# Order of work in two output projections and in the first odd scores of a decoder trunk

### What does this kernel compute?

```python
def reference(x, mem, ...):                      # x is (1, 512, 1024), mem is (1, 256, 1024), all f32
    for i in range(2):                           # layer 0: gated linear attention (GLA), layer 1: convolution
        x = layer_norm(ALPHA * x + 0.5 * swiglu(x, ffn1_w_gu[i], ffn1_w_down[i]), ...)
        if i == 0:
            y, qm = gla_mix(x @ gla_w_in[0], ...); w_out = gla_w_out[0]
        else:
            y, qm = conv_mix(x @ conv_w_in[0], ...); w_out = conv_w_out[0]
        m = mem_attention(qm, mem, mem_w_kv[i])                  # (1, 512, 512)
        # the output projection: 1024 rows of y and 512 rows of memory attention
        x = layer_norm(ALPHA * x + jnp.concatenate([y, m], axis=-1) @ w_out, ...)
        x = layer_norm(ALPHA * x + 0.5 * swiglu(x, ffn2_w_gu[i], ffn2_w_down[i]), ...)
    return x
```

### What does the change do?

In `residual_out` the residual of the second pair now precedes VectorE's subtraction for chunk `n0 + 6`. In `out_halves` TensorE now computes the memory rows of both last pairs before the mixer's rows of the first of them; their waits go with them. In GLA two k-blocks of `gates_of_r` now stand between the even and the odd scores of the first head.

```diff
             def residual_out(ln, n0):
                 residual_pair(ln, 0, n0 + 3, 1.0, OUT_BANKS[0], scaled=(0,) if ln == LN_CONV_OUT else ())
+                residual_pair(ln, 1, n0 + 4, 1.0, OUT_BANKS[1])
                 split_lo(n0 + 6, 0)
-                residual_pair(ln, 1, n0 + 4, 1.0, OUT_BANKS[1])
...
-                        def memory_part(t):
+                        def memory_part(p, t):
...
                         if h == 0:
-                            pe.wait_ge(lo_ready, n0 + 5 + p)
-                            pe.wait_ge(y_evac, Y_BASE[ln] + 2 * p + 2)
-                            memory_part(0)
-                            memory_part(1)
+                            for ahead in range(2 if p == 0 else 0):
+                                pe.wait_ge(lo_ready, n0 + 5 + ahead)
+                                pe.wait_ge(y_evac, Y_BASE[ln] + 2 * ahead + 2)
+                                memory_part(ahead, 0)
+                                memory_part(ahead, 1)
                             pe.wait_ge(lo_ready, n0 + 7 + p)
...
                 if h:
                     pe.wait_ge(state_done, (TB - 1) * (h - 1) + 1)
                 else:
+                    gates_of_r(0, 2)
                     pe.wait_ge(pt_evac, 2 * HEADS)
...
             keys_and_att(0)
-            gates_of_r(0, 2)
             outputs(0, 3)
```

More of the change, by code:

```diff
@@ L2181, in out_halves @@
                             if h:
-                                memory_part(t)
+                                memory_part(p, t)
                             for k in range(B_K):
```

### What did one profiled run look like?

One profiled execution on the slowest core, in us unless ns is written; L12 is line 12 of the kernel. 1 busy time (PEld: TensorE's weight loads), 2 busy tenths in 40 slices (PEclk: granted clock), 3 DMA queues, 4 the chain that ended last, 5 costly groups with the idle time before them and its releaser, 6 DMA issues.

```text
span 2025.7 us, 33884 instructions
## 1 busy us (share of the span) xinstructions
PE 2007.7 (99%) x13253; PEld 1839.4 (91%) x13253; DVE 1355.1 (67%) x1851; ACT 811.9 (40%) x1165; POOL 816.3 (40%) x575
## 2 busy tenths in 40 slices
PE   9999999999999999999999999999999999999998
PEld 9899998888988999999899999989887799999887
DVE  4477774554425768887466888746899986777646
ACT  5433351263433354444234444423353434434422
POOL 1588830044423357880015877001100435887000
PEclk9999999999999999999999999999999999999999
DMA  7533332332212235453232545323544222332222
GB/s 253 208 125 124 124 130 91 113 102 67 84 32 73 96 103 164 147 166 107 92 103 94 166 145 166 107 95 101 187 125 177 83 97 92 104 104 93 86 96 99
DMA packets 227015, 239.10 MB, mean 118 GB/s; under 512 B 5935, under 2 KB 219309, under 8 KB 225132
## 3 DMA queue, kind: packets, MB, share of 16 engines
q1 hardware_dynamic: 225196, 234.63, 35.2%
q10 hardware_dynamic: 1728, 3.21, 0.5%
HBM read 215.80 MB, written 22.02 MB: 117 GB/s over the span
## 4 chain that ended last, share of the span: by engine, by line
PE 89%; DVE 4%; POOL 3%; ACT 2%; issue 2%; DMA 1%; DVEq 0%; SPq 0%; ACTq 0%; POOLq 0%
PE bank L1879 12%; PE bank L1881 12%; PE bank L1880 12%; PE bank L2015 11%; PE bank L2017 11%; PE bank L2016 11%; PE bank L1890 3%; PE bank L1891 3%; PE bank L1892 3%; PE bank L1969 1%; ACT whi L712 1%; DVE wlo L1191 1%; PE bank L1974 1%; PE bank L2339 1%; PE bank L2338 1%
## 5 line engine op out<-in xcount | busy, mean ns | idle before, releaser
L712 ACT CAST whi<-raw 128x2048 fp32r<-128x2048 f32 (+3 forms) x190 | 322.8, 1699 | 866.2 <-POOL scratch L596 435.0
L1191 DVE TENSOR_TENSOR wlo<-raw,whi 128x2048 fp32r<-128x2048 f32 (+2 forms) x164 | 360.9, 2200 | 232.9 <-ACT whi L712 232.7
L573 POOL TENSOR_TENSOR tiny<-tiny 128x2 f32<-128x2 f32 (+1 forms) x13 | 9.4, 726 | 567.1 <-DVE tiny L1471 567.1
L536 POOL TENSOR_TENSOR wlo<-raw,whi 128x256 fp32r<-128x256 f32 x128 | 101.5, 829 | 300.4 <-DVE wlo L1191 176.2
L592 POOL TENSOR_TENSOR raw<-raw 128x512 f32<-128x512 f32 x72 | 217.2, 3017 | 0.0
L1879 PE MATMUL bank<-h_hi,whi 128*128 128x512 f32 x528 | 207.1, 392 | 0.0
L1881 PE MATMUL bank<-h_hi,wlo 128*128 128x512 f32 x528 | 205.5, 389 | 0.0
L1880 PE MATMUL bank<-h_lo,whi 128*128 128x512 f32 x528 | 205.5, 389 | 0.0
L596 POOL TENSOR_TENSOR scratch<-raw,s 128x512 f32<-128x512 f32 x72 | 152.9, 2124 | 53.7 <-DVE ex_lo L1198 53.7
L2015 PE MATMUL bank<-t_hi,ex_hi 128*128 128x256 f32 x576 | 164.0, 285 | 1.5 <-DVE bank L1250 0.9
L2015 PE MATMUL bank<-t_hi,whi 128*128 128x256 f32 x576 | 163.7, 284 | 1.7 <-DVE bank L1258 1.7
(11 more groups left out here) (376 smaller groups left out, 5807.9 us busy)
## 6 DMA issues: line engine op xcount, KB each, us to landing
raw<-in_ffn_w_gu_dram SPq DMA_DIRECT2D x88, 1024.0 KB, 4.9
raw<-in_ffn_w_down_dram SPq DMA_DIRECT2D x32, 896.0 KB, 4.6
raw<-in_ffn_w_down_dram SPq DMA_DIRECT2D x32, 512.0 KB, 3.4
raw<-in_gla_w_in_dram SPq DMA_DIRECT2D x14, 1024.0 KB, 5.1
early_raw<-in_conv_w_in_dram SPq DMA_DIRECT2D x18, 512.0 KB, 4.2
lo_scratch<-early_lo SPq DMA_DIRECT2D x18, 512.0 KB, 3.3
diag_scratch<-diag_tmp SPq DMA_DIRECT2D x8, 1024.0 KB, 7.8
raw<-in_conv_w_in_dram SPq DMA_DIRECT2D x16, 512.0 KB, 5.1
```

The costliest lines, as they stand in the source:

```text
L536: last = nc.gpsimd.tensor_tensor(to[:, k, :], whole[:, k, :], high[:, k, :].bitcast(F32), ALU.subtract)
L712: nc.scalar.copy(whi[:, s, 0:kc, 0:width], raw[:, s, 0:kc, 0:width]).then_inc(hi_ready, 1)
L1191: nc.vector.tensor_tensor(wlo[:, s, 0:kc, 0:width], raw[:, s, 0:kc, 0:width], whi[:, s, 0:kc, 0:width].bitcast(F32), ALU.subtract).then_in ...
```

### What were the times without the change?

| what | before |
|---|---|
| median of the runs (lowest to highest) | 2028.52 us (2028.18 to 2030.37) |
| time of the profiled execution | 2027.72 us |
| its span in the trace | 2025.7 us |
| TensorE busy | 2007.7 us (99%) |
| VectorE, ScalarE, GpSimd busy | 67%, 40%, 40% |
| TensorE in the chain that ended last | 89% |
| granted TensorE clock, mean | 0.998 |

### Did it help?

The kernel needs nearly the same time, 0.29% more.

The changed kernel took 2034.68 us, the median of nine runs (2030.90 to 2037.56), against 2028.38 us for the kernel before on the same chips (2027.02 to 2030.37). The ratio is 1.0029, with a 95% interval of 1.0019 to 1.0040: slower by some 6 us. The profiled execution took 2035.54 us; its span is 2033.6 us, with a mean granted clock of 0.995.

A forecast was written before the change was run, and what follows sets the result against it. TensorE, 99% busy, was taken to bound the kernel. Plus 4.2 us in GLA, plus 4.1 us in the convolution layer and minus 1.2 us at the gates made about plus 7 us: 2035.5 us, range 2031 to 2039.

The forecast's parts named there:

- TensorE bounds the kernel, and only its waits can be won: Whole kernel: TensorE is 99% busy, so only its waits at three places, 2.5 us and 1.2 us, can be won.
- The gate blocks hide the 1.2 us ahead of the odd scores: GLA, before the first odd scores: the moved gate k-blocks should hide TensorE's 1.2 us wait.
- The wait for the residual moves ahead and grows to 3.4 us in GLA: GLA output projection: TensorE waits from 670.5 to about 673.9 for the second pair's residual, before the second memory part.
- Then 0.8 us of waiting for the subtraction and 1.8 us for GpSimd's split: GLA projection, after the second memory part: TensorE waits 0.8 us for VectorE's subtraction, then about 1.8 us for GpSimd.
- GpSimd's split takes between 5.57 us (VectorE idle) and 8.15 us (VectorE busy): GLA projection, following chunk's split: starting at 677.6 it ends between 683.2 and 685.8; TensorE wants it at 683.4.
- In the convolution layer VectorE and TensorE stand as in GLA, within a microsecond: Convolution layer's output projection: same engine positions as GLA, so some 5 us of waiting replace 0.7 us.
- Sum plus 4.2, plus 4.1, minus 1.2: Whole kernel: GLA projection plus 4.2, convolution projection plus 4.1, gates minus 1.2, about plus 7 us.
- The other side, all three waits gone for 2024.8 us: Both projections and gates: VectorE finishes the second pair early enough, minus 3.7 us; faster by over 0.2% had chance 0.06.

### Why was the prediction right?

The main cause of the loss is how the new orders of TensorE and VectorE meet in the two output projections. TensorE now needs the second pair's residual right behind one memory part of 2.9 us. VectorE's subtraction, which the next mixer's rows need, comes only after that residual, and GpSimd's split of the following chunk only after that subtraction. Before, the subtraction came first, and TensorE had 2.9 us of memory rows and 5.8 us of mixer's rows to cover the residual; only 1.83 us (GLA) and 0.63 us (convolution) were left to wait. After, the stretch from the first memory part to the last pair's mixer rows grew from 13.59 to 17.18 us in GLA and from 12.36 to 16.08 us in the convolution layer. Together with 1.6 us won at the gates this makes plus 5.7 us, and the medians differ by 6.3 us. Each new order alone costs more than the two together: with VectorE's order alone put back the kernel took 2042.65 us, with TensorE's alone 2041.64 us, and with both put back, so that the moved gate blocks alone were left of the change, 2026.68 us.

- *TensorE bounds the kernel, and only its waits can be won.* Right. It was 99% busy before and is so after.
- *The gate blocks hide the 1.2 us ahead of the odd scores.* Right. With this part alone the wait is gone from the trace, the stretch there is 1.6 us shorter, and the kernel took 2026.68 us against 2027.86 us, which the timing cannot tell from no change (0.9985 to 1.0004).
- *The wait for the residual moves ahead and grows to 3.4 us in GLA.* Right: 3.06 us. VectorE's operations took 0.69 us each in this stretch, as foreseen, with GpSimd idle. That what is waited for here depends on both orders was shown by undoing one at a time: with VectorE's order put back it was 7.57 us and the kernel took 2042.65 us; with TensorE's order put back the first mixer's rows waited 6.76 us for the subtraction, and the kernel took 2041.64 us.
- *Then 0.8 us of waiting for the subtraction and 1.8 us for GpSimd's split.* Right in its end, not in its steps. In the changed kernel there was no wait for the subtraction and only 0.72 us for GpSimd, because TensorE ran the second memory part at half its clock (granted 0.50 for 3.4 us) and so arrived later. With the wait filled by extra matmuls the clock there stayed at 1.00, and the two waits appeared as 0.47 and 1.75 us; the last pair's mixer rows started when GpSimd ended, as in the changed kernel, and the time was 2037.09 us, no shorter (about 1.7 us of it is a half-clock stretch that had moved behind the wait for GpSimd in GLA). The half clock is thus hidden behind GpSimd's split, and the sum, which was built on that split's end, held. The prediction had no fall of the clock in it; that this one cost nothing was luck.
- *GpSimd's split takes between 5.57 us (VectorE idle) and 8.15 us (VectorE busy).* Right: 7.44 us in both projections, partly beside VectorE. The Trainium skill ("SBUF — State Buffer", section "Who interferes with whom") says that a VectorE instruction with two SBUF inputs contends with a GpSimd instruction that reads SBUF, and one with at most one such input, outside the modes that use two ports, does not. The traces agree: the same residual scaling from two SBUF tiles took 0.69 us before GpSimd began and up to 1.22 us beside it, while the residual's read of a bank took 0.69 us beside GpSimd too.
- *In the convolution layer VectorE and TensorE stand as in GLA, within a microsecond.* Nearly. Before, the subtraction began 0.46 us after the first memory part in GLA and 0.77 us ahead of it in the convolution layer. These are 1.2 us, the difference between the waits of 1.83 and 0.63 us.
- *Sum plus 4.2, plus 4.1, minus 1.2.* A little large: plus 3.59, plus 3.72, minus 1.6. In GLA GpSimd's split ended about half a microsecond earlier than was assumed.
- *The other side, all three waits gone for 2024.8 us.* It would have needed VectorE's whole residual within the first memory part's 2.9 us; from the start of its scaling to the end of the second residual it took 5.6 us.

What stays open: the changed kernel's runs spread over 6.7 us, those of before over 3.4 us. The half-clock stretches, which differ in number and length between profiled executions, are about the right size for that (some 1.7 us lost in each 3.4 us that nothing hides), but where the stretches lay is known of single profiles alone, and no run tried to set those ahead of the changed places. The mean granted clock of every run agrees: the three runs of the changed kernel at 0.997 or 0.998 took 2030.90 to 2032.52 us, the six at 0.995 or 0.996 took 2034.61 to 2037.56 us.

### What carries over to other kernels?

When two engines feed a third, moving independent work to the front on the consumer helps only if what that work itself waits for is ready; here it swapped a wait that 8.7 us of matmuls nearly covered for one that 2.9 us had to cover. Follow the producer's order to its last user: a subtraction that began 6.8 us later in GLA, counted from the first memory part, also put back another engine's split behind it. A consumer slowed in a stretch where something else is still being made loses nothing there, so look for what ends last before blaming the clock. With the first wait filled the half clock stood behind the next wait in one of the two projections, and there it cost about 1.7 us.

### What was not expected of the hardware?

In the convolution layer a wait of 1.97 us was followed within 0.7 us by 3.4 us at the lower of the clock's two levels (1.2 in place of 2.4 GHz, granted 0.50), while in GLA before the change a wait of 1.83 us was followed by the full clock. Twenty-four matmuls of 256 columns that took 2.9 us at the full clock took about 4.5 us there. The Trainium skill ("TensorE: Matmul & The Clock Gate", section "What's actually happening") says that the gate has two levels and goes by how busy TensorE was recently; the granted clock of 0.50 and 1.00 agrees.

In the longer waits the clock fell while TensorE was still idle, and the stretches at half clock were longer: 6.8 us in each projection with VectorE's order put back (waits of 7.57 and 6.50 us), and 10.2 us and 6.8 us with TensorE's order put back (waits of 6.76 and 5.41 us). The wait alone does not set the length, nor whether the clock falls: with the wait for the residual filled with extra matmuls, a wait of 1.75 us for GpSimd in GLA was followed by some 3.4 us at half clock, one of 1.73 us in the convolution layer by none.
